# First pair of a fused SwiGLU product: eight plain block products in place of seven combined ones, and its operands prepared by one vector engine in two-chunk operations

## The chip, the cores and the metric

The kernel runs on one core of one Trainium2 chip. The metric is the device time of one execution in microseconds (us). Before the change the median of three runs is 1951.01 us (1949.31 to 1956.21).

A core has five engines with an instruction queue each: PE (TensorE: matmuls, which write PSUM banks), DVE (VectorE), ACT (ScalarE), POOL (GpSimd) and SP, which here only issues DMAs. They run side by side and wait for each other through counting semaphores.

## The reference

One layer of a decoder for 1024 prompt tokens and 32 sample tokens (1056 columns together): two attention branches, their merge with a residual, then a feed-forward and a gated per-layer embedding. The change lies where the merge ends and the feed-forward begins:

```python
def ffn_and_ple(x, p, g_ffn, w_gu, w_down, g_ple, w_ple_gate, w_ple_proj):
    gu = rmsnorm(x, g_ffn) @ w_gu                # 1024 -> 2 * 2816: gate and up
    x = x + (jax.nn.silu(gu[..., :D_FF]) * gu[..., D_FF:]) @ w_down
    gate = jax.nn.sigmoid(rmsnorm(x, g_ple) @ w_ple_gate)
    return x + gate * (p.astype(x.dtype) @ w_ple_proj)
```

All is float32.

## The kernel before

The order of the work is written out by hand, engine by engine; no scheduler moves anything. Activations lie transposed in SBUF: the residual `XR` has 8 chunks of 128 channels (k = 0 to 7) by 1056 token columns. PE takes a float32 product as three products of rounded parts: an operand is split into a high part (a cast, on ACT) and a low part (operand minus high part, on DVE or POOL), and high x high, low x high and high x low are accumulated. So each operand has to be cast and subtracted before PE can use it.

**Pairs.** `w_gu` is worked in 22 pairs (`PAIRS`), each of 128 gate columns and the 128 up columns that belong to them. For a pair, gate and up by the upper and lower four channel chunks give four weight blocks a11, a12, a21, a22 (4 x 128 columns each); two halves of the token columns by the same two channel halves give four activation blocks b11, b12, b21, b22 (4 chunks x 528 columns). The kernel multiplies these 2 x 2 blocks by seven products instead of eight (f = 0 to 6), the Strassen-Winograd form: weight sums s2, s3 and others (`weight_form`) against activation sums t1 to t4 (t3 = b22 - b12, t1 = b12 - b11, t2 = t3 + b11, t4 = b21 - t2). Each product is done in two steps s of 264 columns, 12 matmuls each (4 chunks x 3 parts), so a pair has 168 matmuls (`form_product`, L2577 to L2600). DVE adds the seven results up (v6, c11 and so on, L2096 to L2147), ACT applies silu, and the hidden rows `hst` go out to memory. The activation forms are the same for all 22 pairs and are built once; the weight forms are new for each pair: SP loads two 512 KB blocks (`load_hidden`, L954), POOL makes the sums, ACT the high parts (`high_weight`, L1593) and POOL the low parts (L1244 to L1262), into one buffer per form.

**The start of this stage.** While PE computes the output projection and then 24 small products of the per-layer embedding (`pjs`, u = 0 to 23, which leave through three SBUF slots and a store each), the weight forms of pair 0 are made by DVE in advance (L2022, L2040). When the root mean square of the residual is known (`rv_done`), DVE scales the chunks (`normed5`, L2061) and the sums and splits begin, chunk by chunk (528 columns): DVE makes t3, t2, t4 and the low parts of t2, t3, t4; POOL makes t1 and the low parts of b11, b21, b12/t1 and b22 (L1229 to L1242); ACT makes all high parts between its copies of the small products (L1638 to L1655). PE waits per form and chunk (`xf_lo[f]`) and works f = 0, 1, ... of pair 0 as they come; the load of pair 1's weights waits until t2 is made and t3 is split, since its buffer lies over t3 (L983).

The functions that the change touches:

Of the kernel before, what the change touches and what calls it, by code (L numbers as in the profile page):

```python
# [49 lines left out]
def program(nc, a, o):  # L50

    ctx = ExitStack()
    with ctx:
# [231 lines left out]
        rawG = at("rawG", after[0], [P, KC, P])  # L285
        assert t_base - KC * P * 4 >= after[1]
# [344 lines left out]
        HIGHS = [(f, i) for i in range(4) for f in (0, 2, 3)] + [(f, i) for f in (1, 4, 6, 5) for i in range(4)]  # L631

        def half(k, h):
            return XR[:, k, :].rearrange("p (t h i) -> p h t i", t=NT, h=2)[:, h]
# [3 lines left out]

        def b11(i):
            return half(i, 0)  # L640

        def b12(i):
            return half(i, 1)

        def b21(i):
            return half(4 + i, 0)

        def b22(i):
            return half(4 + i, 1)
# [31 lines left out]

        EVENTS = [("v6", 0), ("v6", 1), ("c11", 0), ("c11", 1), ("v7", 0), ("v7", 1), ("u2", 0), ("w", 0), ("u2", 1), ("w", 1),
                  ("u1", 0), ("u1", 1), ("g2", 0), ("g2", 1)]

        def event(n, what, s):
            return 14 * n + EVENTS.index((what, s)) + 1

        def projected(eng, u):

            if u < 8:  # L690
                eng.wait_ge(pj_outd, u + 1)
            else:
                eng.wait_ge(pj_outa, u - 7)
# [14 lines left out]
        def _(sp):  # L708
# [250 lines left out]
            def store_hidden(n):  # L959
# [3 lines left out]
                for h in range(2):  # L963
                    sp.dma_start(rows[:, h], thirds(hst[n % 2][:, h])).then_inc(hf_st[n % 2], 16)
# [17 lines left out]
            sp.wait_ge(t2_done, 4)  # L982
            sp.wait_ge(xf_lo[3], 4)  # L983
            load_hidden(1)
            for n in range(2, PAIRS):
                sp.wait_ge(wf_lo, 7 * (n - 1))
                load_hidden(n)
                store_hidden(n - 2)

            def load_down(n):  # L990
                t, k, j = n // NFF, n % NFF, n % 3
                if n == 0:
                    sp.wait_ge(wf_lo, 7 * PAIRS)
# [62 lines left out]
        def _(pool):  # L1056
# [232 lines left out]
        def _(act):  # L1289
# [303 lines left out]
            def high_weight(n, f):  # L1593
                act.wait_ge(ra_ld[n % 2], 32 * (n // 2 + 1))
                if f in (1, 3, 4):
                    act.wait_ge(ws_done, 4 * n + 3)
                if f == 6:
                    act.wait_ge(ws_done, 4 * n + 4)
                if n:
                    act.wait_ge(p_mm, 14 * (n - 1) + 2 * f + 2)  # L1600
                nc.scalar.copy(wfh[:, f].rearrange("p (k n) -> p k n", k=4), weight_form(n, f)).then_inc(wf_hi, 1)  # L1601

            for c in range(KC):
# [11 lines left out]
                for f in {4: (0, 1, 2), 5: (3, 4), 6: (5, 6)}.get(c, ()):  # L1615
# [1078 lines left out]
```

## Time and profile before

| | before |
|---|---|
| median of three runs | 1951.01 us (1949.31 to 1956.21) |
| profiled execution: span, first to last instruction | 1948.9 us |
| PE busy | 1858.2 us (95%) |
| DVE, POOL, ACT busy | 943.0, 846.3, 701.8 us (48%, 43%, 36%) |
| chain that ended last | PE 83%, DVE 8%, issue 3%, ACT 3%, POOL 2% |

The profile shows one execution; its own device time is not given apart from the span, which lies 2.1 us under the median of the runs. Busy shares are averages over stages. Tiles are called by the program's names: `XR` the residual, `xfh` and `xfl` high and low parts of the activation forms, `wfh` and `wfl` those of the weight forms, `rawA` and `rawG` loaded weights, `pjs` the small products on their way out, `pair` and `bank` PSUM.

### The profile page before, as it was taken

To read this page: it belongs to the slowest core of one execution; us is meant where nothing else is said; L and a number is where in the kernel's file an instruction comes from. 1 tells how busy PE (TensorE), PEld (TensorE's weight loads), DVE (VectorE), ACT (ScalarE), POOL (GpSimd) and SP (SyncE) were. 2 spreads that over 40 slices of the span, in tenths; PEclk is the share of its full clock that TensorE was granted. 3 is DMA by queue.
4 is the path that set the end of the run, shared out by engine and by line. 5 is a ranking of instruction groups with operands and counts; after the bars stand their busy time and mean duration, and the time that the engine had idled before them with its cause. 6 is when DMAs were issued, how large, how long until landed. Compare 5 with 4: busy or idle time off the path is not lost.

```text
span 1948.9 us, 29847 instructions
## 1 busy us (share of the span) xinstructions
PE 1858.2 (95%) x11901; PEld 1751.1 (90%) x11901; DVE 943.0 (48%) x1347; ACT 701.8 (36%) x1154; POOL 846.3 (43%) x545
## 2 busy tenths in 40 slices
PE   5999999999899999989999899999999989999999
PEld 3687899999888889869999789999999989999998
DVE  3350035545365565016633774444444455774864
ACT  4521133323544453126322533333233324542542
POOL 2221112212323231123455687677676637881840
PEclk8999999999999999989999989999999989999999
DMA  6122515433534445564352223223232176662622
GB/s 182 38 78 74 172 56 167 141 116 95 150 89 121 106 143 178 215 231 170 123 162 77 101 77 92 73 66 99 67 86 80 48 247 212 206 214 89 204 71 92
DMA packets 215223, 243.96 MB, mean 125 GB/s; under 512 B 25435, under 2 KB 178847, under 8 KB 215091
## 3 DMA queue, kind: packets, MB, share of 16 engines
q1 hardware_dynamic: 200748, 224.43, 37.4%
q10 hardware_dynamic: 13318, 17.57, 2.5%
q8 instruction: 90, 1.47, 0.3%
q14 instruction: 43, 0.34, 0.1%
q0 software_dynamic: 1024, 0.13, 0.1%
HBM read 186.68 MB, written 55.42 MB: 124 GB/s over the span
## 4 chain that ended last, share of the span: by engine, by line
PE 83%; DVE 8%; issue 3%; ACT 3%; POOL 2%; DMA 1%; SPq 1%; ACTq 1%; DVEq 0%; POOLq 0%
PE pair L2598 17%; PE bank L2272 16%; PE pair L2620 9%; PE bank L2506 7%; PE bank L2598 6%; PE pair L2506 5%; PE bank L2223 5%; PE pair L2397 3%; PE bank L2620 3%; PE pair L2223 2%; PE pair L2382 2%; DVE dd L1863 1%; PE pair L2202 1%; PE pair L2370 1%; DVE xfl L2067 1%
## 5 line engine op out<-in xcount | busy, mean ns | idle before, releaser
L2598 PE MATMUL pair<-xfh,wfh 128*128 128x264 f32 x920 | 265.4, 288 | 7.2 <-DVE xfl L2067 7.2
L2272 PE MATMUL bank<-acth,fwh 128*128 128x352 f32 x768 | 264.3, 344 | 2.9 <-DVE nrow L1875 1.8
L2598 PE MATMUL pair<-xfl,wfh 128*128 128x264 f32 x920 | 263.7, 287 | 0.0
L2598 PE MATMUL pair<-xfh,wfl 128*128 128x264 f32 x920 | 263.5, 286 | 0.0
L1070 POOL TENSOR_TENSOR fwl<-fraw,fwh 128x1024 fp32r<-128x1024 f32 x32 | 77.2, 2412 | 411.6 <-ACT fwh L1336 411.6
L2272 PE MATMUL bank<-acth,fwl 128*128 128x352 f32 x768 | 252.0, 328 | 0.0
L2272 PE MATMUL bank<-actl,fwh 128*128 128x352 f32 x768 | 251.9, 328 | 0.0
L1276 POOL TENSOR_TENSOR wdl<-wdr,wdh 128x1024 fp32r<-128x1024 f32 x66 | 164.7, 2499 | 114.6 <-ACT wdh L1703 113.8
L1258 POOL TENSOR_TENSOR wfl<-rawA,wfh 128x512 fp32r<-128x512 f32 x105 | 140.9, 1343 | 113.0 <-ACT wfh L1601 113.0
L2177 DVE TENSOR_TENSOR hbl<-hbr,hbh 128x352 fp32r<-128x352 f32 x66 | 147.5, 2239 | 84.0 <-ACT hbh L1705 84.0
L2598 PEld LDWEIGHTS pair<-xfh,wfh 128*128 128x128 f32 x920 | 175.5, 191 | 9.4 <-DVE xfl L2067 6.5
L2598 PEld LDWEIGHTS pair<-xfh,wfl 128*128 128x128 f32 x920 | 176.0, 191 | 0.0
L2598 PEld LDWEIGHTS pair<-xfl,wfh 128*128 128x128 f32 x920 | 175.7, 191 | 0.0
L2272 PEld LDWEIGHTS bank<-acth,fwh 128*128 128x128 f32 x768 | 149.0, 194 | 9.4 <-issue 4.2
L2272 PEld LDWEIGHTS bank<-actl,fwh 128*128 128x128 f32 x768 | 149.3, 194 | 1.7
L2272 PEld LDWEIGHTS bank<-acth,fwl 128*128 128x128 f32 x768 | 148.6, 193 | 0.0
L2620 PE MATMUL pair<-hbh,wdh 128*128 128x352 f32 x396 | 129.6, 327 | 10.4 <-POOL wdl L1276 5.7
L2620 PE MATMUL pair<-hbh,wdl 128*128 128x352 f32 x396 | 129.4, 327 | 0.0
L2620 PE MATMUL pair<-hbl,wdh 128*128 128x352 f32 x396 | 128.8, 325 | 0.0
L1703 ACT CAST wdh<-wdr 128x1024 fp32r<-128x1024 f32 x66 | 69.2, 1049 | 145.6 <-PE pair L2620 136.4
L1601 ACT CAST wfh<-rawA 128x512 fp32r<-128x512 f32 x107 | 66.2, 618 | 142.4 <-PE pair L2598 108.0
L2598 PE MATMUL bank<-xfh,wfh 128*128 128x264 f32 x312 | 89.7, 287 | 6.2 <-POOL xfl L1231 5.4
(421 smaller groups left out, 4675.1 us busy)
## 6 DMA issues: line engine op xcount, KB each, us to landing
wdr<-in_w_down SPq DMA_DIRECT2D x66, 512.0 KB, 3.9
rawA<-in_w_gu SPq DMA_DIRECT2D x43, 512.0 KB, 5.6
fraw<-in_w_in SPq DMA_DIRECT2D x32, 512.0 KB, 4.9
kvg<-in_cache_kv SPq DMA_DIRECT2D x32, 512.0 KB, 8.8
scratch_zT<-fout ACTq DMA_DIRECT2D x24, 528.0 KB, 3.4
scratch_hf<-hst SPq DMA_DIRECT2D x44, 264.0 KB, 3.2
hbr<-scratch_hf SPq DMA_DIRECT2D x66, 176.0 KB, 3.9
gs<-scratch_zT SPq DMA_DIRECT2D x16, 528.0 KB, 3.7
```

The lines of the kernel that those rows point to most:

```text
L1070: nc.gpsimd.tensor_tensor(fwl[j][:], fraw[j][:], fwh[j][:].bitcast(F32), ALU.subtract).then_inc(f_lo, 1)
L1258: nc.gpsimd.tensor_tensor(wfl[:, f].rearrange("p (k n) -> p k n", k=4), weight_form(n, f), wfh[:, f].rearrange("p (k n) -> p k n", k=4).bi ...
L1276: nc.gpsimd.tensor_tensor(wdl[n % 3][:], wdr[n % 3][:], wdh[n % 3][:].bitcast(F32), ALU.subtract).then_inc(wd_lo, 1)
L1601: nc.scalar.copy(wfh[:, f].rearrange("p (k n) -> p k n", k=4), weight_form(n, f)).then_inc(wf_hi, 1)
L1703: nc.scalar.copy(wdh[n % 3][:], wdr[n % 3][:]).then_inc(wd_hi, 1)
L2177: nc.vector.tensor_tensor(hbl[n % 3][:], hbr[n % 3][:], hbh[n % 3][:].bitcast(F32), ALU.subtract).then_inc(hb_lo, 1)
L2223: ins = nc.tensor.matmul(BANK[u % 3][0:rows, :], x[:, k, i * P:i * P + rows], w[:, q % 2, k, :], start=n == 0, stop=n == 3 * KC - 1)
L2272: ins = nc.tensor.matmul(BANK[u % 2][:, 0:TW], w[j][:, k, :], x[:, k, cut(t)], start=m == 0, stop=m == 3 * KC - 1)
L2397: ins = nc.tensor.matmul(pC[:, m * 256 + skip:(m + 1) * 256], vf[:, j, :], pt[:, base + j * 256 + skip:base + (j + 1) * 256], start=j == 0 ...
L2506: ins = nc.tensor.matmul(out, w[i](k), x[j](k), start=n == 0, stop=n == total - 1)
L2598: ins = nc.tensor.matmul(out, w[i][:, f, k * P:(k + 1) * P], x[j][f][:, k, sub(s)], start=k == 0 and (i, j) == (0, 0), stop=k == 3 and (i, ...
L2620: ins = nc.tensor.matmul(bank_down(c), (wdh, wdl)[i][n % 3][:, c * P:(c + 1) * P], (hbh, hbl)[j][n % 3][:], start=k == 0 and (i, j) == (0, ...
```

## The change

Pair 0 no longer uses the seven combined products. Its gate and up columns are computed by plain blocks: four outputs (token half h, gate or up) in two column steps each, and each sums two blocks (`first_product`): 8 products of 24 matmuls, 192 in all. They need b11, b21, b12 and b22 but no sum, and only the four plain weight blocks, which are kept in form buffers 3 to 6; buffers 0 to 2 are free for pair 1 from the start. The hidden rows of pair 0 are silu(gate) x up straight from PSUM (`silu_first`, `hidden_first`) into a buffer that lies over `rawA0`, so pair 2's load now waits for pair 0's store.

All sums and low parts of the activations go to DVE, in operations of two chunks (1056 columns) instead of one; POOL has none. ACT's casts take two chunks as well. DVE copies 5 of the small products instead of 8, ACT 19 instead of 16, in groups of 3, 3, 3, 3, 3 and 4 with one cast behind each. The rest renumbers counts, since pair 0 now has 4 weight forms and 8 products. Cut to its core:

```diff
-                    sp.dma_start(rows[:, h], thirds(hst[n % 2][:, h])).then_inc(hf_st[n % 2], 16)
+                    sp.dma_start(rows[:, h], thirds((hst[n % 2] if n else hst0)[:, h])).then_inc(hf_st[n % 2], 16)
...
-            sp.wait_ge(t2_done, 4)
-            sp.wait_ge(xf_lo[3], 4)
+            sp.wait_ge(t2_done, 2)
+            sp.wait_ge(xf_lo[3], 2)
             load_hidden(1)
-            for n in range(2, PAIRS):
-                sp.wait_ge(wf_lo, 7 * (n - 1))
+            store_hidden(0)
+            sp.wait_ge(hf_st[0], 32)
+            load_hidden(2)
+            for n in range(3, PAIRS):
+                sp.wait_ge(wf_lo, weights_before(n - 1))
                 load_hidden(n)
                 store_hidden(n - 2)
...
-            for i in range(4):
-                pool.wait_ge(t3_done, i + 1)
-                nc.gpsimd.tensor_tensor(b12(i), b12(i), b11(i), ALU.subtract).then_inc(t1_done, 1)
-                low_form(0, i, b11)
-            for i in range(4):
-                low_form(2, i, b21)
-            for i in range(4):
-                low_form(4, i, b12)
-            for i in range(4):
-                low_form(6, i, b22)
...
                 if n == 1:
                     for j in range(3):
                         pool.wait_ge(pj_st[j], 16 * KC)
+                    low_weight(1, 0)
...
+            out = PJ_DVE
+            for count, (x, m) in zip((3, 3, 3, 3, 3, 4), HIGHS):
+                for u in range(out, out + count):
                     proj_out(u)
-                act.wait_ge(xnorm, 2 * i + 2)
-                high_form(0, i, b11)
-                high_form(2, i, b21)
-                act.wait_ge(t3_done, i + 1)
-                nc.scalar.copy(xfh[3][:, i], t3x[:, i]).then_inc(xf_hi, 1)
-            for i in range(4):
-                act.wait_ge(t2_done, i + 1)
-                high_form(1, i, b11)
...
+                out += count
+                high_form(x, m)
+            high_form("t3", 0)
+            high_form("t3", 1)
+            high_form("b22", 0)
+            high_form("b22", 1)
+            silu_first(0, v6, g1_done)
+            high_form("t2", 0)
+            high_form("t2", 1)
+            high_weight(1, 0)
+            high_form("t4", 0)
+            high_form("t4", 1)
+            silu_first(1, v7, sl2_done)
+            high_weight(1, 1)
+            high_weight(1, 2)
+            high_form("t1", 0)
+            high_form("t1", 1)
+            for f in range(3, 7):
+                high_weight(1, f)
+            for n in range(1, PAIRS):
...
-                    a11, a12, a21, a22 = blocks_of(0)
-                    dve.wait_ge(ra_ld[0], 32)
-                    nc.vector.tensor_tensor(weight_form(0, 3), a11, a21, ALU.subtract).then_inc(ws_done, 1)
-                    dve.wait_ge(ws_done, 1)
-                    nc.vector.tensor_tensor(a21, a21, a22, ALU.add).then_inc(ws_done, 1)
-                    dve.wait_ge(ws_done, 2)
-                    nc.vector.tensor_tensor(weight_form(0, 1), a21, a11, ALU.subtract).then_inc(ws_done, 1)
-                low_weights({5: (0, 1, 2), 6: (3, 4), 7: (5, 6)}.get(c, ()))
+                low_weights({5: (0, 1), 6: (2,), 7: (3,)}.get(c, ()))
...
-            for i in range(4):
-                normed5(i)
-                normed5(4 + i)
-                dve.wait_ge(xnorm, 2 * i + 2)
-                nc.vector.tensor_tensor(t3(i), b22(i), b12(i), ALU.subtract).then_inc(t3_done, 1)
-            for i in range(4):
-                dve.wait_ge(t1_done, i + 1)
-                dve.wait_ge(xf_lo[0], i + 1)
-                nc.vector.tensor_tensor(b11(i), t3(i), b11(i), ALU.add).then_inc(t2_done, 1)
-            for i in range(4):
-                low_form(1, i, b11)
-            for i in range(4):
-                low_form(3, i, t3)
-
...
+            for k in range(4):
+                normed5(k)
+            for m in range(2):
+                normed5(4 + m)
+                low_form("b11", m)
+            for m in range(2):
+                normed5(6 + m)
+            for x in ("b21", "b12"):
+                for m in range(2):
+                    low_form(x, m)
+            dve.wait_ge(xnorm, KC)
+            for m in range(2):
+                nc.vector.tensor_tensor(x_form("t3", m), x_form("b22", m), x_form("b12", m), ALU.subtract).then_inc(t3_done, 1)
+            for x in ("t3", "b22"):
+                for m in range(2):
+                    low_form(x, m)
+            for m in range(2):
+                dve.wait_ge(xf_lo[4], m + 1)
+                dve.wait_ge(t3_done, m + 1)
+                nc.vector.tensor_tensor(x_form("t1", m), x_form("b12", m), x_form("b11", m), ALU.subtract).then_inc(t1_done, 1)
+            for m in range(2):
+                dve.wait_ge(xf_lo[0], m + 1)
+                dve.wait_ge(t1_done, m + 1)
+                nc.vector.tensor_tensor(x_form("t2", m), x_form("t3", m), x_form("b11", m), ALU.add).then_inc(t2_done, 1)
+            for m in range(2):
+                low_form("t2", m)
+            hidden_first(0, v6, g1_done, h1_done)
+            for m in range(2):
+                dve.wait_ge(xf_lo[2], m + 1)
+                nc.vector.tensor_tensor(x_form("t4", m), x_form("b21", m), x_form("t2", m), ALU.subtract).then_inc(t4_done, 1)
+            for m in range(2):
+                low_form("t4", m)
+            hidden_first(1, v7, sl2_done, h2_done)
+            for m in range(2):
+                low_form("t1", m)
+            dve.wait_ge(xf_lo[4], 4)
+            dve.wait_ge(xf_lo[1], 2)
...
+                    if n == 1 and s == 0 and k == 0:
+                        pe.wait_ge(xf_lo[f], 4 if f == 4 else 2)
...
+            def first_product(h, up, s):
+                q = 4 * h + 2 * up + s
+                if q == 0:
+                    pe.wait_ge(rv_done, NT)
+                if q in (1, 2, 3, 5):
+                    projected(pe, NT * KC - (0, 3, 2, 1, 0, 4)[q])
+                out = bank_first(h, up, s)
+                for j in range(2):
+                    x, slot = FORM[("b11", "b21", "b12", "b22")[2 * h + j]], 3 + 2 * up + j
+                    for k in range(4):
+                        if q % 4 == 0 and k % 2 == 0:
+                            pe.wait_ge(xf_lo[x], k // 2 + 1)
+                        if h == 0 and s == 0 and k == 0:
+                            pe.wait_ge(wf_lo, 2 * up + j + 1)
+                        for a, b in ((wfh, xfh), (wfh, xfl), (wfl, xfh)):
+                            ins = nc.tensor.matmul(out, a[:, slot, k * P:(k + 1) * P], b[x][:, k, sub(s)],
+                                                   start=(j, k) == (0, 0) and (a, b) == (wfh, xfh), stop=(j, k) == (1, 3) and a is wfl)
+                ins.then_inc(p_mm, 1)
+
+            for h in range(2):
+                for up in range(2):
+                    for s in range(2):
+                        first_product(h, up, s)
+            for n in range(1, PAIRS):
```

In the order of the instructions, three places matter. First DVE, from the last copies of small products to the sums (`x2` is a row that repeats; `xfl_183` is the low part of b11, `_187` of b21, `_191` of b12 and later t1, `_189` of t3, `_195` of b22, `_185` of t2). Before:

```order
L2057 COPY pjs<-bank 128x352 x2
L2062 SCALAR_TENSOR_TENSOR XR<-XR,gv,rvB 128x1056 x2
L2076 TENSOR_TENSOR t3x<-XR 128x528
...
L2080 TENSOR_TENSOR XR<-t3x,XR 128x3x176 x4
L2067 TENSOR_TENSOR xfl_185<-XR,xfh_184 128x528 x4
L2067 TENSOR_TENSOR xfl_189<-t3x,xfh_188 128x528 x4
```

and now:

```order
L2072 COPY pjs<-pair 128x352
L2077 SCALAR_TENSOR_TENSOR XR<-XR,gv,rvB 128x1056 x5
L2082 TENSOR_TENSOR xfl_183<-XR,xfh_182 128x1056
...
L2082 TENSOR_TENSOR xfl_187<-XR,xfh_186 128x1056 x2
L2082 TENSOR_TENSOR xfl_191<-XR,xfh_190 128x1056 x2
L2102 TENSOR_TENSOR t3x<-XR 128x1056 x2
L2082 TENSOR_TENSOR xfl_189<-t3x,xfh_188 128x1056 x2
L2082 TENSOR_TENSOR xfl_195<-XR,xfh_194 128x1056 x2
L2109 TENSOR_TENSOR XR<-XR 128x6x176 x2
L2113 TENSOR_TENSOR XR<-t3x,XR 128x6x176 x2
L2082 TENSOR_TENSOR xfl_185<-XR,xfh_184 128x1056 x2
```

The low parts of the plain blocks stand ahead of the sums, and t1 (L2109), which was POOL's, is DVE's.

Second ACT, behind the last cast of b12. Before, behind the last small product:

```order
L1634 CAST xfh_184<-XR 128x528 x4
L1664 COPY s_206<-bank 128x264 x2
L1634 CAST xfh_190<-XR 128x528 x4
L1634 CAST xfh_194<-XR 128x528 x4
L1634 CAST xfh_192<-XR 128x528 x4
L1601 CAST wfh<-rawA_198 128x512
L1601 CAST wfh<-sx 128x512
```

and now:

```order
L1653 CAST xfh_184<-XR 128x1056 x2
L1607 CAST wfh<-rawA_198 128x512
L1653 CAST xfh_192<-XR 128x1056 x2
L1658 ACTIVATE v_209<-pair 128x264 x2
L1607 CAST wfh<-sx 128x512
L1607 CAST wfh<-rawA_198 128x512
L1653 CAST xfh_190<-XR 128x1056 x2
L1607 CAST wfh<-sx 128x512
L1607 CAST wfh<-rawA_198 128x512 x3
```

Pair 1's first weight cast (`rawA_198`) stands between the casts of t2 (`xfh_184`) and t4 (`xfh_192`), and t1's casts (`xfh_190`) behind its third.

Third POOL, behind its sums for the mean square. Before:

```order
L1219 TENSOR_TENSOR rv_177<-rv_177,tmp 128x352
L1235 TENSOR_TENSOR XR<-XR 128x3x176
L1231 TENSOR_TENSOR xfl_183<-XR,xfh_182 128x528
...
L1231 TENSOR_TENSOR xfl_187<-XR,xfh_186 128x528 x4
L1231 TENSOR_TENSOR xfl_191<-XR,xfh_190 128x528 x4
L1231 TENSOR_TENSOR xfl_195<-XR,xfh_194 128x528 x4
L1251 TENSOR_TENSOR sx<-rawA_198 128x512
```

and now:

```order
L1233 TENSOR_TENSOR rv_177<-rv_177,tmp 128x352
L1245 TENSOR_TENSOR wfl<-rawA_198,wfh 128x512
L1257 TENSOR_TENSOR sx<-rawA_198 128x512
L1259 TENSOR_TENSOR rawA_198<-rawA_198 128x512
L1261 TENSOR_TENSOR sx<-rawA_198 128x512
L1245 TENSOR_TENSOR wfl<-sx,wfh 128x512
```

POOL goes from the mean square straight to pair 1's weights, and splits the first plain block ahead of the three sums.

## Rows read from the trace of the kernel before

**Rows 1.** Windows: stretch, length; busy us (instructions) PE, PEld, DVE, ACT, POOL; PEclk, DMA.
```profile
1080.00:1100.00 20.00, 20.00 (x122) 19.36 (x121) 15.31 (x15) 12.58 (x25) 8.18 (x5) 1.00 0.51 179
1100.00:1110.00 10.00, 4.65 (x29) 3.96 (x27) 9.93 (x8) 6.39 (x13) 8.71 (x5) 0.89 0.34 117
1110.00:1120.00 10.00, 5.93 (x24) 4.93 (x24) 10.00 (x6) 6.51 (x13) 10.00 (x7) 0.67 0.01 2
1120.00:1130.00 10.00, 9.86 (x64) 9.86 (x65) 10.00 (x9) 0.64 (x1) 10.00 (x7) 0.76 0.14 41
1130.00:1140.00 10.00, 6.09 (x36) 4.98 (x34) 9.97 (x10) 4.64 (x8) 8.58 (x6) 0.75 0.67 169
1140.00:1150.00 10.00, 10.00 (x63) 10.00 (x64) 7.58 (x14) 4.21 (x10) 9.41 (x8) 0.74 0.01 2
1180.00:1560.00 380.00, 380.00 (x3132) 380.00 (x3132) 172.78 (x337) 118.35 (x242) 264.97 (x203) 1.00 0.27 75
```

**Rows 2.** Timeline of PE: start, duration, engine, line, tiles, [idle before, releaser].
```profile
1102.72 0.32 PE L2506 MATMUL bank<-pTh,pjl 128*128 128x352 f32 x1
...
1110.87 0.59 PE L2598 MATMUL bank<-xfh,wfh 128*128 128x264 f32 x1 [3.43 <-POOL xfl L1231]
1111.26 0.42 PE L2598 MATMUL bank<-xfl,wfh 128*128 128x264 f32 x1
...
1114.12 0.42 PE L2598 MATMUL bank<-xfh,wfl 128*128 128x264 f32 x1
...
1139.98 0.59 PE L2598 MATMUL pair<-xfh,wfh 128*128 128x264 f32 x1 [0.67 <-DVE xfl L2067]
...
1145.36 0.29 PE L2598 MATMUL pair<-xfh,wfh 128*128 128x264 f32 x1
...
1147.18 0.28 PE L2598 MATMUL pair<-xfh,wfh 128*128 128x264 f32 x1
...
1167.57 0.28 PE L2598 MATMUL pair<-xfh,wfh 128*128 128x264 f32 x1
```

**Rows 3.** Timeline of DVE at the start of the stage.
```profile
1084.89 0.53 DVE L2057 COPY pjs<-pair 128x352 f32<-128x352 f32 x1 [0.43 <-PE pair L2506]
...
1088.21 2.54 DVE L2062 SCALAR_TENSOR_TENSOR XR<-XR,gv,rvB 128x1056 f32<-128x1056 f32 x2
1090.78 0.71 DVE L2076 TENSOR_TENSOR t3x<-XR 128x528 f32<-128x528 f32 x1
...
1095.07 1.71 DVE L2076 TENSOR_TENSOR t3x<-XR 128x528 f32<-128x528 f32 x1
```

**Rows 4.** One line of DVE (PSUM operand): count, min/median/max ns.
```profile
L2105 DVE TENSOR_TENSOR v<-s,pair x32: 416/429/433, 1127.0 to 1540.7; 128x264 f32<-128x264 f32 x32
```

**Rows 5.** Timeline of ACT.
```profile
1084.85 1.27 ACT L1626 ACTIVATE rvB<-rv 128x352 f32<-128x352 f32 x3
...
1093.55 0.81 ACT L1631 COPY pjs<-pair 128x352 f32<-128x352 f32 x2
...
1095.96 0.46 ACT L1631 COPY pjs<-bank 128x352 f32<-128x352 f32 x1 [1.05 <-DMA scratch_pjT<-pjs]
1096.31 1.17 ACT L1634 CAST xfh<-XR 128x528 fp32r<-128x528 f32 x2
```

**Rows 6.** Timeline of POOL, weight forms of pair 1.
```profile
1133.00 1.27 POOL L1251 TENSOR_TENSOR sx<-rawA 128x512 f32<-128x512 f32 x1 [1.26 <-DMA rawA<-in_w_gu]
1134.35 1.62 POOL L1253 TENSOR_TENSOR rawA<-rawA 128x512 f32<-128x512 f32 x1
...
1139.32 1.75 POOL L1258 TENSOR_TENSOR wfl<-sx,wfh 128x512 fp32r<-128x512 f32 x1
1141.03 1.28 POOL L1258 TENSOR_TENSOR wfl<-rawA,wfh 128x512 fp32r<-128x512 f32 x1
```

**Rows 7.** Timeline of SP's queue, weight loads of pairs 1 and 2.
```profile
1127.12 3.87 SPq L957 DMA_DIRECT2D rawA<-in_w_gu  x4
```

**Rows 8.** Line of all weight loads (L957): time from issue to landing.
```profile
DMA to landing us min/median/max: 4.0/5.7/7.7
```

More of the change, by code:

```diff
@@ L630, in program, with weights_before, products_before, x_form @@
         PAIRS, STEPS = NFF, NT * NFF
-        HIGHS = [(f, i) for i in range(4) for f in (0, 2, 3)] + [(f, i) for f in (1, 4, 6, 5) for i in range(4)]
-        def half(k, h):
-            return XR[:, k, :].rearrange("p (t h i) -> p h t i", t=NT, h=2)[:, h]
+        HIGHS = [(x, m) for x in ("b11", "b21", "b12", "t3", "b22", "t2", "t4", "t1") for m in range(2)]
+        FORM = {"b11": 0, "t2": 1, "b21": 2, "t3": 3, "b12": 4, "t1": 4, "t4": 5, "b22": 6}
+        PJ_DVE = 5
+        def weights_before(n):
+            return 7 * n - 3 if n else 0
+        def products_before(n):
+            return 14 * n - 6 if n else 0
+        def x_form(x, m):
+            if x == "t3":
+                return t3x[:, 2 * m:2 * m + 2].rearrange("p k (t i) -> p k t i", t=NT)
+            first, h = {"b11": (0, 0), "t2": (0, 0), "b12": (0, 1), "t1": (0, 1), "b21": (4, 0), "t4": (4, 0), "b22": (4, 1)}[x]
+            return XR[:, first + 2 * m:first + 2 * m + 2, :].rearrange("p k (t h i) -> p h k t i", t=NT, h=2)[:, h]
+        def split_form(buf, x, m):
+            return buf[FORM[x]][:, 2 * m:2 * m + 2].rearrange("p k (t i) -> p k t i", t=NT)
         def thirds(x):
             return x.rearrange("p (t i) -> p t i", t=NT)
[L639 to L649, printed above, removed]
         def blocks_of(n):
@@ L1614, in _ @@
                     act.wait_ge(pj_lo, 2)
[L1615 removed]
+                for f in {4: (0, 1), 5: (2,), 6: (3,)}.get(c, ()):
                     high_weight(0, f)
@@ L1644, in _, with high_form @@
-            for i in range(4):
-                act.wait_ge(t2_done, i + 1)
-                high_form(1, i, b11)
-            def rest_of_forms():
-                for i in range(4):
-                    act.wait_ge(t1_done, i + 1)
-                    high_form(4, i, b12)
-                for i in range(4):
-                    high_form(6, i, b22)
-                for i in range(4):
-                    act.wait_ge(t4_done, i + 1)
-                    high_form(5, i, b21)
-            for n in range(PAIRS):
-                at_p = 14 * n + 1
+            def high_form(x, m):
+                if x in ("b11", "b12"):
+                    act.wait_ge(xnorm, 2 * m + 2)
+                elif x in ("b21", "b22"):
+                    act.wait_ge(xnorm, 2 * m + 6)
+                elif x == "t3":
+                    act.wait_ge(t3_done, m + 1)
+                elif x == "t2":
+                    act.wait_ge(t2_done, m + 1)
+                elif x == "t4":
+                    act.wait_ge(t4_done, m + 1)
+                else:
+                    act.wait_ge(t1_done, m + 1)
+                    act.wait_ge(p_mm, 8)
+                nc.scalar.copy(split_form(xfh, x, m), x_form(x, m)).then_inc(xf_hi, 1)
@@ new lines, in hidden_first @@
+            def hidden_first(h, gate, gate_done, done):
+                for s in range(2):
+                    dve.wait_ge(p_mm, 4 * h + s + 3)
+                    dve.wait_ge(gate_done, s + 1)
+                    nc.vector.tensor_tensor(hst0[:, h, sub(s)], gate[:, s], bank_first(h, 1, s), ALU.mult).then_inc(done, 1)
+            for k in range(4):
[5 more added lines that the diff above has]
+                normed5(6 + m)
@@ L2115, in _ @@
                     nc.vector.tensor_tensor(sg1[:, s], s1[:, s], bank_p(n, 2, s), ALU.add).then_inc(ev_done, 1)
-                if n == 0:
-                    for i in range(4):
-                        low_form(5, i, b21)
                 for s in range(2):
```

132 lines of the change are left out of this document (60 added, 72 removed).

## The prediction

> **What bounds the kernel now.** I read the windows around the change first, then the timeline of PE at their edges, then DVE, ACT, POOL and SP in the same stretch. In the windows the reader is to look at PE busy and PEclk together: PE is full up to 1100 and again from 1140, and for the 380 us behind 1180 it is busy 380.00 at clock 1.00 [rows 1]. Between 1100 and 1150 it is idle 5.35 + 4.07 + 0.14 + 3.91 = 13.5 us, and its clock is 0.67 to 0.89 [rows 1]. In the same windows DVE is busy 9.93, 10.00, 10.00 and 9.97 of 10 us and POOL 8.71, 10.00, 10.00 and 8.58 [rows 1]: the forms are being made, and PE waits for them.
>
> The edges in time: the last of the small products starts at 1102.72 and ends at 1103.0, pair 1 starts at 1147.18 and pair 2 at 1167.57 [rows 2]. Pair 1 runs without a wait, so a matmul takes (1167.57 - 1147.18) / 168 = 0.1214 us at full clock. Pair 0's 168 are then worth 20.4 us and stand in 44.2. From 1167.57 on PE sets the pace and the same 20 pairs follow in both kernels, so I compute when pair 2 starts in the new one; the difference is the gain. After an idle of 3.43 us PE restarts at half rate: from 1111.26 to 1114.12 there are 13 steps, 0.220 us each, the level of 1.2 GHz against 2.4 [rows 2]. Half rate lasted 3.4 us from 1110.87, and 5.4 us from 1139.98, where PE stopped waiting, to 1145.36 [rows 2].
>
> **DVE's price.** A normed chunk (1056 columns, two SBUF inputs) costs 2.54 / 2 = 1.27 us, and a sum of 528 columns 0.71, while POOL is idle; the same sum costs 1.71 a few us later, when POOL works beside it [rows 3]. In the new kernel POOL has nothing from the mean square until pair 1's weights arrive, so the quiet price holds for almost all of it. A two-chunk sum or split is not in this trace. The normed chunk of the same length says 1.27; a slope through 264 columns (0.43 [rows 4]) and 528 (0.71) says 1.28, less some overlap between neighbours; two contended singles say 3.42. I take 1.25 and keep 3.42 for a rival.
>
> **Up to t2.** The root mean square is ready when ACT's last exponential ends, 1084.85 + 1.27 = 1086.1 [rows 5]; DVE's fifth and now last copy ends at 1085.4 [rows 3], so it starts 2.1 us before the 1088.21 of now. Eight normed chunks and the two splits of b11 that stand among them take it to 1086.1 + 10 x 1.27 = 1098.8. ACT follows: a two-chunk cast costs as much as two singles, 1.17 at most [rows 5], so b21's second cast ends at 1100.0. Then the copies of small products bind. A slot is free again 1.96 us after its copy ended: copy 12 ends at 1093.55 + 0.45 = 1094.0, and copy 15 waits for that store until 1095.96 [rows 5]. Copies 17, 20 and 23 share a slot: 17 ends at 1100.5, 20 at 1100.5 + 1.96 + 0.45 = 1102.9, 23 at 1105.3, and the second cast of b12 stands behind it: 1106.4. DVE has been waiting for it for some 3 us. From there it has 11 operations to the end of t2 (one split of b12, two t3, four splits of t3 and b22, two t1, two t2): 1106.4 + 11 x 1.25 = 1120.1.
>
> **Pair 0 on PE.** The small products end at 1103.0 as now, since the same round trip of stores paces them. PE can go on at once: b11 and b21 are split by 1101.5. It has 192 matmuls, 24 more than before (2.9 us): 1103.1 + 192 x 0.1214 = 1126.4. The latest operand is b22, needed at 1103.1 + 108 x 0.1214 = 1116.2 and 0.7 later; it is the sixth and seventh of DVE's 11 operations. The cover is 1.7 to 2.3 us (its halves come at 1113.9 and 1115.1); beyond it every us of DVE or ACT costs PE one.
>
> **Pair 1's weights.** The load is issued when t2 is done, 1120.1 (t3 is split by then), and not at 1127.12 as now [rows 7]. Now it lands at 1133.0 [rows 6], 5.9 us after the issue; the line says 4.0 to 7.7, median 5.7 [rows 8]. I take 5.9: 1126.0. Behind the waiting cast of the first block on ACT stand t4's casts and pair 0's second silu; who waits for those is DVE, not PE. Then cast 0.6 (half a two-chunk one), POOL's split 1.28: form 0 is ready at 1127.9, and PE has waited 1.5 us. Form 1 needs three sums, a cast and a split more. POOL's operations cost 1.27 or 1.28 in quiet and 1.62 to 1.75 beside DVE's splits [rows 6]; DVE's two splits of t4 fall just here. 0.6 + 1.28 + (1.27 + 2 x 1.62) + 0.6 + 1.75 and 0.1 of handovers make 8.9: form 1 at 1134.9. All quiet it is 7.7; if each of the two splits of t4 held POOL for its full 1.25, 10.2. I stay with 8.9, nearest to the rows.
>
> The rows show a split and a POOL sum stretching each other by parts (1.28 to 1.62 here). The Trainium skill ("SBUF — State Buffer", section "Who interferes with whom") says of a DVE instruction with two SBUF inputs beside a GpSimd one that reads SBUF that whoever comes second fully blocks. By that rule long DVE operations are bad neighbours, which speaks against two-chunk ones: form 1 would come at 10.2 instead of 8.9 and the sum below would be 1939.1. The 0.35 us seen is about half of the 0.63 that a 528-column operation would block for, so the trace agrees with the direction, not with the full length.
>
> Form 0's 24 matmuls run from 1127.9 to 1130.8, PE idles 4.1 us, and form 1 starts at 1134.9. From there POOL needs at most 1.75 us a form and PE 2.9, so no later weight is late. The other operands: t1's low part, with DVE beside POOL, comes by about 1142, and PE asks for it (form 4) at about 1145.6. DVE's additions wait behind that split, but form 5 is the first to need one. Pair 2: its load now waits for pair 0's store, which waits for pair 0's last hidden row, about 1133 (two operations of 0.43, PSUM operand [rows 4]). With the longest landing of the loads for store and load, 1133 + 2 x 7.7 = 1148.4, plus three sums and a split, 5.1: 1153.5. It is hidden, narrowly at that bound. ACT stands at that load too, with pair 1's silu behind it; nobody needs that before pair 2.
>
> **The sum.** Form 1 at 1134.9; 144 matmuls of 0.1214, 17.5; after 4.1 us of idle 20 of them at 0.220, between the two durations seen, 20 x 0.099 = 2.0. Pair 2 starts at 1154.4 instead of 1167.6: 13.2 us earlier. The removed pieces outside (four sums and three splits of pair 0's weights on DVE before 1080) lie beside a full PE and are worth nothing; were that cover gone, they would give about 0.7 each. The profiled span, 1948.9, lies 2.1 under the median, and what is outside the span does not change, so I take the 13.2 off the median: 1951.0 - 13.2 = 1937.8.
>
> Bounds of the unknown: landing at 4.0 (-1.9), quiet weights (-1.2), no half rate (-2.0) and 1.19 for a two-chunk operation (-1.3) give 1931.4. Landing at 7.7 (+1.8), blocked weights (+1.3), half rate for 5.4 us (24 matmuls, +0.4) and 2 us lost to a late b22 give 1943.3.
>
> **Rivals.**
> - *No real stall in pair 1.* Early landing and quiet POOL bring form 1 near 1131.5, with PE's gap under 2 us and full clock. Against it: two waits in a row, and t4's splits lie in the way. 1931 to 1934.
> - *A second stall.* All four splits that DVE still has (t4, t1) hold POOL, 7.7 + 4 x 1.25 = 12.7 instead of 8.9, and PE falls to half rate once more (+2.4): 1937.8 + 3.8 + 2.4 = 1944.0. For it: half rate came back several times in the stretch of now. Against it: t1's casts come behind the weights' casts, too late to hold form 1. That ACT's copies and casts set the pace, so that "DVE alone" is not what happens, ends in the same place: 3 us later everywhere is 1941.
> - *The slow price is DVE's own.* If the 1.71 is not POOL's doing but that of the strided operands or of ACT, every two-chunk operation costs 3.42. On the path to t2 lie 13 of them (two splits of b11 and the 11): 13 x 2.17 = 28 us, and the load, form 1 and pair 2 move with them: 1937.8 + 28 = 1966. It decides from 13.2 / 13 = 1.0 us too much per operation, 2.25 each. Against it: 0.71 and 1.71 are the same instruction on the same operands, before and after POOL's first operation.
>
> **How the numbers follow.** Forecast 0.62, no real stall 0.16, second stall or ACT's pace 0.18, slow DVE 0.04. The forecast's own range is 1934 to 1941. The 8-in-10 range takes in the bounds on both sides: 1931 to 1945. A measurement of this kernel can tell about 0.5%, 9.8 us, from no change, so faster means under 1941.2: the first two cases, 0.78. The third lies within 0.5%: 0.18. Slower: 0.04.
>
> **What will show it.** In the new profile: splits and sums of 1056 columns at 1.2 to 1.3 us while POOL is idle; PE without a gap from the small products through all 192 matmuls, ending near 1126; the load of pair 1 issued near 1120; one gap of about 4 us between forms 0 and 1 of pair 1, with 0.22 us per matmul behind it; pair 2 starting near 1154 and PE full from there. Wrong would be: two-chunk operations over 2 us, a PE wait for b22 inside pair 0, a gap in pair 2 (its load behind the store), or an end earlier by much more or less than pair 2's start.

## The result, and the profile after

The changed kernel takes 1939.84 us (median of 4 runs, 1938.48 to 1942.11), the kernel before 1952.48 in the same comparison (4 runs): ratio 0.994, 95% interval 0.9928 to 0.9953, 12.6 us less. The forecast was 1937.8.

The profiled run took 1942.11 us, span 1940.4. Code that the change doesn't touch moves from run to run: over the ten profiles of this document what lies ahead of the changed stretch ends between 1078.4 and 1081.9 us, and what lies behind it takes 371.1 to 376.4. So I compare a stretch inside the span, with the same two ends in every kernel: from the start of DVE's first copy of a small product to the start of the last gate-and-up matmul (the last of pair 21). The two rows are in the timelines, of before:

```profile
1079.28 0.52 DVE L2057 COPY pjs<-pair 128x352 f32<-128x352 f32 x1 [0.44 <-PE pair L2506]
...
1575.32 0.28 PE L2598 MATMUL pair<-xfh,wfl 128*128 128x264 f32 x1
```

and of after:

```profile
1081.42 0.52 DVE L2072 COPY pjs<-pair 128x352 f32<-128x352 f32 x1 [0.44 <-PE pair L2539]
...
1564.05 0.28 PE L2626 MATMUL pair<-xfh,wfl 128*128 128x264 f32 x1
```

That is 496.04 us before and 482.63 after, 13.4 less; 13.2 was forecast. After's run came to the stretch 2.14 us later than before's: subtract 2.14 from a time below to set it beside a time of the prediction.

The windows of after (columns as in [rows 1]) show the holes of [rows 1] closed up to 1120, with POOL at rest. A small one (0.85 us) is left between 1120 and 1130, and one large one between 1130 and 1140, with the clock down to 0.85:

```profile
1100.00:1110.00 10.00, 10.00 (x74) 9.95 (x73) 6.35 (x6) 5.91 (x10) 0.00 (x0) 1.00 0.46 157
1110.00:1120.00 10.00, 10.00 (x84) 10.00 (x84) 10.00 (x10) 6.31 (x8) 0.00 (x0) 1.00 0.00 0
1120.00:1130.00 10.00, 9.15 (x75) 8.94 (x74) 7.32 (x8) 4.55 (x6) 1.85 (x2) 1.00 0.40 107
1130.00:1140.00 10.00, 5.29 (x34) 5.08 (x34) 5.98 (x6) 5.13 (x9) 8.98 (x6) 0.85 0.35 107
1140.00:1150.00 10.00, 10.00 (x83) 10.00 (x82) 5.19 (x9) 1.80 (x5) 9.70 (x8) 0.98 0.40 110
...
1180.00:1560.00 380.00, 380.00 (x3133) 380.00 (x3132) 170.52 (x336) 116.02 (x237) 258.34 (x198) 1.00 0.28 77
```

The waits of PE from 1083 to 1175 (total, times, longest) are two, both for POOL's lower halves of pair 1's weights, none inside pair 0:

```profile
PE bank L2626 <- POOL wfl L1245: 4.7, 1, 4.7
PE pair L2626 <- POOL wfl L1245: 0.8, 1, 0.8
```

DVE's timeline answers to [rows 3]. A two-chunk operation is 1.25 or 2.42 for two; the brackets are its waits for ACT's casts; in the last two rows, splits beside POOL, two take 3.82 and 4.43:

```profile
1094.44 1.25 DVE L2082 TENSOR_TENSOR xfl<-XR,xfh 128x1056 fp32r<-128x1056 f32 x1
...
1103.73 1.26 DVE L2082 TENSOR_TENSOR xfl<-XR,xfh 128x1056 fp32r<-128x1056 f32 x1 [0.77 <-ACT xfh L1653]
1107.87 1.26 DVE L2082 TENSOR_TENSOR xfl<-XR,xfh 128x1056 fp32r<-128x1056 f32 x1 [2.88 <-ACT xfh L1653]
...
1118.47 2.42 DVE L2113 TENSOR_TENSOR XR<-t3x,XR 128x1056 f32<-128x1056 f32 x2
...
1128.99 3.82 DVE L2082 TENSOR_TENSOR xfl<-XR,xfh 128x1056 fp32r<-128x1056 f32 x2 [2.68 <-ACT xfh L1653]
...
1137.51 4.43 DVE L2082 TENSOR_TENSOR xfl<-XR,xfh 128x1056 fp32r<-128x1056 f32 x2 [4.02 <-ACT xfh L1653]
```

The chain of waits (start, length, what) holds the rest: a store that ACT's last copy waits for, the cast behind that copy, the load issued at 1120.91 ([rows 7]: 1127.12), POOL's sums at 2.27 and 2.17 ([rows 6]: 1.27 and 1.62), and form 1, whose 24 matmuls take 4.52 where 24 at full clock take 2.92:

```profile
1104.46 1.86 DMA scratch_pjT<-pjs
...
1106.41 0.45 ACT pjs L1637
1106.86 0.98 ACT xfh L1653
...
1120.91 0.38 SPq L968
1121.30 0.04 issue
1121.34 5.99 DMA rawA<-in_w_gu
...
1129.43 2.27 POOL sx L1257
1131.70 0.07 issue
1131.77 2.17 POOL rawA L1259
...
1137.38 4.52 PE bank L2626 x24
...
1150.64 2.92 PE bank L2626 x24
```

### The profile page after: what moved, and what is told of

It reads as the page before. It is cut to its first block, busy times and chain, and to the rows that moved or that the text cites. A ratio compares the mean times of both kernels' runs of the same rounds, so it can differ in the third digit from the quotient of the medians.

```text
span 1940.4 us, 29821 instructions
## 1 busy us (share of the span) xinstructions
PE 1851.6 (95%) x11925; PEld 1746.7 (90%) x11925; DVE 917.1 (47%) x1323; ACT 700.6 (36%) x1140; POOL 808.1 (42%) x525
## 4 chain that ended last, share of the span: by engine, by line
PE 80%; DVE 8%; ACT 3%; issue 3%; DMA 2%; POOL 2%; SPq 1%; ACTq 1%; DVEq 0%; POOLq 0%
PE pair L2626 16%; PE bank L2305 15%; PE pair L2671 8%; PE bank L2539 7%; PE bank L2626 6%; PE pair L2539 5%; PE bank L2256 5%; PE pair L2430 3%; PE bank L2671 3%; PE pair L2256 2%; PE pair L2415 2%; DVE dd L1887 1%; PE pair L2235 1%; DMA wdr<-in_w_down 1%; PE pair L2403 1%
## 5 line engine op out<-in xcount | busy, mean ns | idle before, releaser
L2626 PE MATMUL pair<-xfh,wfh 128*128 128x264 f32 x880 | 250.4, 285 | 0.8 <-POOL wfl L1245 0.8
L2626 PE MATMUL pair<-xfh,wfl 128*128 128x264 f32 x880 | 249.7, 284 | 0.0
L2626 PE MATMUL pair<-xfl,wfh 128*128 128x264 f32 x880 | 249.7, 284 | 0.0
L2626 PEld LDWEIGHTS pair<-xfh,wfh 128*128 128x128 f32 x880 | 165.4, 188 | 1.1 <-POOL wfl L1245 1.1
L2626 PEld LDWEIGHTS pair<-xfh,wfl 128*128 128x128 f32 x880 | 165.7, 188 | 0.0
L2626 PEld LDWEIGHTS pair<-xfl,wfh 128*128 128x128 f32 x880 | 165.4, 188 | 0.0
L2626 PE MATMUL bank<-xfh,wfh 128*128 128x264 f32 x296 | 84.9, 287 | 4.7 <-POOL wfl L1245 4.7
```

The costliest lines, as they stand in the source:

```text
L2626: ins = nc.tensor.matmul(out, w[i][:, f, k * P:(k + 1) * P], x[j][f][:, k, sub(s)], start=k == 0 and (i, j) == (0, 0), stop=k == 3 and (i, ...
```

## The experiments

Theory: the gain is DVE at its quiet price because POOL rests, plus a pair 0 whose operands are no sums; what is left is the chain t2, load, POOL's sums. Rivals: one of the two parts is the whole gain; DVE's price comes from form or operands; clock and gap have other causes. "Stretch" is the interval defined above.

| kernel | median us (runs) | ratio to before, 95% | stretch us | against before |
|---|---|---|---|---|
| before | 1952.5 / 1951.9 / 1950.4 | | 496.04 | |
| changed | 1939.84 (4) | 0.994, 0.9928 to 0.9953 | 482.63 | -13.4 |
| e1 seven forms, DVE alone | 1942.86 (5) | 0.9951, 0.9937 to 0.9965 | 486.95 | -9.1 |
| e2 plain products, shared | 1946.02 (8) | 0.9968, 0.9957 to 0.9978 | 489.66 | -6.4 |
| e3 POOL kept busy | 1949.79 (1) | | 495.66 | -0.4 |
| e4 fillers | 1933.22 (1) | | 481.37 | -14.7 |
| e5 early load | 1935.39 (5) | 0.9921, 0.9907 to 0.9936 | 478.19 | -17.9 |
| e6 cast first | 1934.24 (5) | 0.9917, 0.9903 to 0.9930 | 479.19 | -16.9 |
| e7 both | 1930.58 (4) | 0.9894, 0.9879 to 0.9910 | 476.08 | -20.0 |
| e8 one-chunk | 1939.31 (4) | 0.9935, 0.9916 to 0.9954 | 483.20 | -12.8 |

The three times of before belong to the changed kernel, to e1 to e4, and to e5 to e8. The stretch is read from one profiled execution per kernel. Set against the before of their own comparison, the medians give -12.6 for the changed kernel and -9.0, -5.9, -2.1, -18.7, -15.0, -16.2, -19.8 and -11.1 for e1 to e8: within 3 us of the last column, 4 for e4, which like e3 is one run. So neighbours in the table (e5 and e6) can't be put in order by it.

**e1: seven forms kept, DVE alone**

```diff
 # POOL
-for i in range(4):
-    pool.wait_ge(t3_done, i + 1)
-    nc.gpsimd.tensor_tensor(b12(i), b12(i), b11(i), ALU.subtract).then_inc(t1_done, 1)
-    low_form(0, i, b11)
...
 # DVE, after t3
+for i in range(4):
+    dve.wait_ge(t3_done, i + 1)
+    nc.vector.tensor_tensor(b12(i), b12(i), b11(i), ALU.subtract).then_inc(t1_done, 1)
+    low_form(0, i, b11)
...
```

> The kernel before with one part of the change alone: pair 0 keeps its seven products of block sums and its one-chunk operations, but GpSimd's 20 sums and splits of this stage go to DVE, so that GpSimd is idle until pair 1's weights arrive. Theory (the gain is DVE at its quiet price, and the plain products only say where TensorE may begin): one-chunk operations of 0.65 to 0.75 us instead of 1.7, t2 done near 1108 and the split of t3 near 1116 instead of 1127, so pair 1's weights are there by 1122; pair 0 ends near 1136, pair 2 starts near 1156 instead of 1167.6, and the time is 1936 to 1944, close to the changed kernel. Rival (the gain comes from TensorE beginning on blocks that are no sums): the sums still stand ahead of four of seven forms, pair 0 ends no more than 4 us earlier than before, and the time is 1946 to 1951.

DVE's timeline, SP's load, and PE's waits from 1078 to 1178:

```profile
1107.66 0.71 DVE L2052 TENSOR_TENSOR xfl<-XR,xfh 128x528 fp32r<-128x528 f32 x1 [0.24 <-ACT xfh L1619]
1108.29 2.56 DVE L2069 TENSOR_TENSOR XR<-t3x,XR 128x528 f32<-128x528 f32 x4
1110.77 5.03 DVE L2052 TENSOR_TENSOR xfl<-XR,xfh 128x528 fp32r<-128x528 f32 x8
```

```profile
1118.35 3.84 SPq L957 DMA_DIRECT2D rawA<-in_w_gu  x4
```

```profile
PE pair L2593 <- DVE xfl L2052: 6.3, 5, 2.5
PE bank L2593 <- DVE xfl L2052: 1.3, 2, 0.9
```

The same one-chunk instructions that took 1.71 [rows 3] take 0.62 to 0.70, the load comes at 1118.35, and 9.1 of 13.4 us are won without one plain product. PE still waits for DVE's lower halves (7.6 us in seven waits), which the plain products spare it. The theory's time came out; its rival fell.

**e2: plain products, the work shared**

```diff
 # POOL
+for x in ("b11", "b21", "b12"):
+    for m in range(2):
+        low_plain(x, m)
+for m in range(2):
+    low_plain("b22", m)
+for m in range(2):
+    nc.gpsimd.tensor_tensor(x_form("t1", m), x_form("b12", m), x_form("b11", m), ALU.subtract).then_inc(t1_done, 1)
 # DVE: the same operations removed
```

> The changed kernel with the other part alone: plain products and two-chunk operations stay, but GpSimd makes the lower halves of b11, b21, b12, b22 and t1's difference (10 of the 18 two-chunk operations) beside DVE, as before the change. Theory: both engines pay, about 3.4 us for a two-chunk operation of GpSimd and 2 to 3 for one of DVE; b22's lower half is ready near 1119 where TensorE wants it near 1115, so pair 0 has 2 to 4 us of idle time, GpSimd is free for pair 1's weights only near 1126 and the load comes near 1120; time 1941 to 1947. Rival A (plain products are the gain): within 2 us of the changed kernel, 1938 to 1942. Rival B (only DVE alone gains): back at the time before, 1949 or more.

DVE's and POOL's timelines, and PE's waits for pair 1's weights:

```profile
1102.58 6.87 DVE L2110 TENSOR_TENSOR t3x<-XR 128x1056 f32<-128x1056 f32 x2
...
1123.62 4.60 DVE L2116 TENSOR_TENSOR XR<-t3x,XR 128x1056 f32<-128x1056 f32 x2 [7.27 <-POOL XR L1255]
```

```profile
1101.26 19.83 POOL L1245 TENSOR_TENSOR xfl<-XR,xfh 128x1056 fp32r<-128x1056 f32 x6 [2.30 <-ACT xfh L1667]
```

```profile
PE pair L2629 <- POOL wfl L1259: 5.2, 1, 5.2
PE bank L2629 <- POOL wfl L1259: 2.3, 1, 2.3
```

The time is in the theory's range, the way to it is another. Pair 0 waited for nothing of POOL's; DVE waited 7.27 us for POOL's t1, so t2 and the load came late (load 1128.25, not 1120), and PE waited 5.2 and 2.3 us for pair 1's weights, and 2.3 before pair 0, among the small products, for a copy of ACT's. DVE paid more than in e3 (2.3): 3.4 us for a two-chunk sum of t3, beside POOL's two-chunk splits, which took 3.3 each. Plain products, together with the two-chunk casts and the copies that went to ACT (neither was tested by itself), are worth 6.4 of 13.4 us. The two parts alone sum to 15.5 where both give 13.4: they cover a little of the same waits.

**e3: the company by itself**

```diff
 # POOL, before pair 1's weights
+for k in range(16):
+    nc.gpsimd.tensor_tensor(wfl[:, 0], wfl[:, 1].bitcast(F32), wfl[:, 2].bitcast(F32), ALU.subtract).then_inc(spare2, 1)
+    pool.wait_ge(spare2, k + 4)
```

> The changed kernel plus 3 memsets and 16 idle subtractions of 512 columns on GpSimd (their results are overwritten later), run while DVE makes the sums and splits of the stage; DVE's work is unchanged. It measures the price of the company by itself. Theory: GpSimd's 1.28 us becomes 2.2 to 2.3, DVE's two-chunk split 1.25 becomes 1.9 to 2.4, so the 11 operations from b12's split to t2 take 7 to 12 us longer, TensorE gets gaps in pair 0 and the time is 6 to 12 us above the changed kernel. Rival (the prices of before came from one-chunk operations or from their operands, not from the company): DVE's operations stay at 1.25 and the time does not move by more than 2 us.

POOL's row of the 16, DVE beside it and, in the last row, DVE after POOL was done at 1125.4:

```profile
1089.43 35.95 POOL L1249 TENSOR_TENSOR wfl<-wfl 128x512 fp32r<-128x512 f32 x16
```

```profile
1112.82 4.62 DVE L2111 TENSOR_TENSOR t3x<-XR 128x1056 f32<-128x1056 f32 x2
1117.36 4.61 DVE L2091 TENSOR_TENSOR xfl<-t3x,xfh 128x1056 fp32r<-128x1056 f32 x2
...
1128.76 2.41 DVE L2122 TENSOR_TENSOR XR<-t3x,XR 128x1056 f32<-128x1056 f32 x2
```

Nothing of DVE's, ACT's or PE's work changed, and 13.0 of 13.4 us are gone again (one run; its time is 10.0 above the changed kernel's, in the theory's range). A two-chunk operation takes 2.3 us with company and 1.2 without; POOL's 35.95 / 16 = 2.25 against 1.28. Both engines then finish one operation per 2.25 to 2.3 us. The load came at 1131.2, after POOL was free: it was DVE's price that delayed it. The rival fell.

**e4: fillers in the gap**

```diff
 for s in range(2):
+    if (n, f, s) == (1, 0, 1):
+        pe.wait_ge(h1_done, 1)
+        for k in range(36):
+            nc.tensor.matmul(bank_p(1, 1, 0), wfh[:, 0, k % 4 * P:(k % 4 + 1) * P], xfh[0][:, k % 4, sub(0)], start=True, stop=True)
     form_product(n, f, s)
```

> The changed kernel plus 36 matmuls on operands at hand, between the two halves of form 0 of pair 1, into the bank that form 1 overwrites: they fill the 4.7 us for which TensorE waits for GpSimd there, and the real work is unchanged. Theory (the half-rate stretch after the gap is the clock falling because TensorE stood idle): the granted clock stays at 1.00 through 1130 to 1150, the 24 matmuls of form 1 take 2.92 us instead of 4.52, and pair 2 starts about 1.6 us earlier than in the changed kernel, if the fillers end before the weights are there. Rival (the clock falls there whatever TensorE does): the granted clock is 0.85 there again and form 1 takes 4.5 us. The time itself would move by under 2 us, so the profile decides.

A window, and the chain of waits:

```profile
1130.00:1140.00 10.00, 9.59 (x79) 9.37 (x78) 5.83 (x7) 5.83 (x10) 9.06 (x6) 1.00 0.57 161
```

```profile
1134.72 3.19 PE bank L2626 x24
1137.91 8.74 PE pair L2626 x72
```

The clock stays at 1.00 and form 1 takes 3.19 instead of 4.52 (2.92 was expected; its steps are 0.12 us, the full rate, and what is left is the restart after a wait of 0.4). The stretch is 1.3 us shorter; the rest of this one run's 1933.22 lies in code that is the same (it came to the stretch 2.7 us earlier and took 5.2 less behind it). The half rate came from the gap.

**e5: load of pair 1 early**

```diff
-rawA = [..., at("rawA1", t_base - 4 * KC * P * 4, [P, 2, KC, P])]
+rawA = [..., at("rawA1", late + FSZ, [P, 2, KC, P])]
...
-sp.wait_ge(t2_done, 2)
-sp.wait_ge(xf_lo[3], 2)
 load_hidden(1)
```

(The places of one lower-half buffer and of some buffers of the down stage, and the turns of ACT and POOL at these weights, are changed to match.)

> The changed kernel with pair 1's weights loaded early: the second weight buffer moves to where nothing is read any more once the small products are stored, so that its load no longer waits for t2 (about 1106 instead of 1121), and GpSimd and ScalarE take these weights up at once. Theory (what is left of the stage's idle time is the chain t2, load, GpSimd's sums): the weights land near 1112, GpSimd's three sums run beside DVE's splits at 2.2 to 2.3 us each and cost DVE some 5 to 7 us, t2's lower half comes near 1129, just in time for form 1; TensorE's 5.5 us of waits and the 1.6 us at half rate go, and the time is 1932 to 1936. Rival A (the company decides): DVE falls so far behind that form 1 waits for t2's lower half until 1133 or later, and at most 2 us are won: 1938 or more. Rival B (the load only hid another bound, the sums of b's that form 4 and 5 want): a gap of the same size comes later in pair 1, 1938 to 1941.

PE's waits, and DVE beside POOL's early sums:

```profile
PE pair L2623 <- POOL wfl L1243: 2.5, 2, 1.4
```

```profile
1112.12 4.63 DVE L2079 TENSOR_TENSOR xfl<-XR,xfh 128x1056 fp32r<-128x1056 f32 x2
1116.67 4.61 DVE L2106 TENSOR_TENSOR XR<-XR 128x1056 f32<-128x1056 f32 x2
```

Of the 5.5 us of waits, 2.5 are left, at later weights and at full clock: 1.4 in pair 1, and 1.1 at the first matmul of pair 2, whose load waits for pair 0's store. DVE pays about 1.1 us for each of four operations beside POOL, as foreseen. The stretch is 4.4 us shorter than the changed kernel's, and the time is in the theory's range, with a small part of rival B.

**e6: b12's second cast ahead of the last four copies**

```diff
-for count, (x, m) in zip((3, 3, 3, 3, 3, 4), HIGHS):
+for count, (x, m) in zip((3, 3, 3, 3, 3, 0), HIGHS):
...
     high_form(x, m)
+for u in range(out, NT * KC):
+    proj_out(u)
```

> The changed kernel with ScalarE's second cast of b12 ahead of its last four copies of small products, instead of behind them; the same work otherwise. Theory (DVE's 2.9 us of waiting at that cast comes from the copies, which wait for a store's round trip): the wait goes, t2, the load and both weight forms come 2 to 3 us earlier, the last copy is at most 1 us later and still ahead of TensorE's second product; 1936.5 to 1938.5. Rival (the copies, and the banks they free, are what TensorE needs there): pair 0 gets a gap of 1 us or more, and the time stays within 1 us of the changed kernel, 1939 to 1941.

DVE's timeline (both splits of b12 in one row, no wait between), and PE's waits:

```profile
1102.47 2.43 DVE L2084 TENSOR_TENSOR xfl<-XR,xfh 128x1056 fp32r<-128x1056 f32 x2 [0.77 <-ACT xfh L1653]
```

```profile
PE bank L2628 <- POOL wfl L1245: 2.2, 1, 2.2
```

The 2.88 us went, the load came 3.0 us earlier in the stretch, and of PE's waits 2.2 are left. It gave more than I expected, 3.4 us of the stretch: from the load's issue to POOL's first split it took 6.5 us instead of 7.2, and form 0's wait went altogether. The time, 1934.24, lies below the theory's range; 2.1 of the 5.6 us to the changed kernel's 1939.84 are the two comparisons (their times of before differ as much). The wait of 2.2 us still cost the clock: PE restarted at 0.12 us a step, went on at 0.22 from 1134.07, and form 1 took 4.43 us.

**e7: both**

> Both edits together: weights of pair 1 loaded early, and b12's second cast ahead of the last copies. Theory: the cast's 2.9 us are DVE's, and with the early load DVE is what decides, so t2's lower half comes 2 to 3 us earlier than with the early load alone and no wait of TensorE above 1 us is left between the first product of pair 0 and the end of pair 1: 1931 to 1935, the fastest of all. Rival (the two repair the same wait, so that one is enough): the time of the early load alone within 1 us.

PE's waits from the small products to 1175, and the window:

```profile
PE pair L2625 <- POOL wfl L1243: 0.6, 1, 0.6
```

```profile
1130.00:1140.00 10.00, 10.00 (x85) 10.00 (x84) 8.08 (x12) 6.22 (x11) 5.00 (x4) 1.00 0.27 82
```

1930.58 us, the fastest of all and just under the theory's range: the stretch is 6.6 us shorter than the changed kernel's and 20.0 shorter than before's. PE is full through the gap. The 0.6 us that is left stands at 1150.08, at the first matmul of pair 2. The chain of waits leads from there back to pair 2's load and to pair 0's store, which it waits for: that is the next thing to move. The rival (one edit is enough) fell: with the early load alone it is 1935.4, with the cast alone 1934.2.

**e8: one-chunk operations**

```diff
-nc.vector.tensor_tensor(split_form(xfl, x, m), x_form(x, m), ...)
+nc.vector.tensor_tensor(split_form(xfl, x, m)[:, 0], x_form(x, m)[:, 0], ...)
+nc.vector.tensor_tensor(split_form(xfl, x, m)[:, 1], x_form(x, m)[:, 1], ...)
```

> The changed kernel with DVE's sums and lower halves as one-chunk operations again (36 of 528 columns in place of 18 of 1056); ScalarE's casts stay at two chunks. Theory (the price goes by columns once DVE is alone): two operations at 0.62 to 0.65 us take what one took at 1.22 to 1.25, and the time is that of the changed kernel within 2 us, 1938 to 1942. Rival (the two-chunk form saves a fixed part of each operation): each pair of halves costs 0.3 us or more in addition, t2 comes 3 us later or more and the time is 1943 to 1946.

DVE's timeline, and POOL's sum beside such splits:

```profile
1109.16 0.70 DVE L2083 TENSOR_TENSOR xfl<-XR,xfh 128x528 fp32r<-128x528 f32 x1
1109.78 0.70 DVE L2103 TENSOR_TENSOR t3x<-XR 128x528 f32<-128x528 f32 x1
```

```profile
1131.00 1.75 POOL L1257 TENSOR_TENSOR sx<-rawA 128x512 f32<-128x512 f32 x1
```

One starts 0.62 us after the other, two cost 1.24 where one two-chunk operation costs 1.21 to 1.25. The load came 0.9 us later in the stretch, and the time is in the theory's range: the two-chunk form by itself gives nothing that can be told from the spread here.

## Why the prediction was right

All times on before's clock (2.14 subtracted).

- *DVE's price, 1.25.* Measured 1.21 to 1.26 alone. That POOL's rest makes it so is shown by e1 and e3. The rival's 3.42 with company depends on the company: it is 2.3 beside POOL's 512 columns (e3), and 3.4 only beside POOL's 1056 (e2).
- *Up to t2, 1120.1.* Normed chunks and b11's splits ended at 1098.4 (1098.8 forecast), the copy behind the store's round trip at 1104.7 (1105.3), DVE waited 2.88 (3), t2 was done at 1118.8: 1.3 early, 0.7 of it at the cast. e6 shows that the round trip made that wait.
- *Pair 0, 1126.4 without a gap.* It ran from 1102.9 to 1126.3, no gap. b22's lower half was there 2 us before PE wanted it.
- *Form 0, 1127.9 and 1.5 us of waiting.* 1127.3 and 0.8; load to landing took 6.4 (5.9), which gave back part of t2's lead.
- *Form 1, 1134.9, from a chain of 8.9.* This term was mis-sized: the chain took 1137.34 - 1127.34 = 10.0, form 1 came at 1135.2, PE idled 4.7 (4.1). The three sums took 2.27, 2.17 and 1.27 where I had 1.27 and twice 1.62 (1.2 more), the times between operations came to 0.5 where I had 0.1, and the last split ran quiet, 1.28 where I had 1.75. I had priced POOL beside a split by 1.62 [rows 6], which is POOL beside a one-chunk split; beside a two-chunk one it took 2.17 to 2.31, and e8, with one-chunk splits, shows 1.62 to 1.75 again. The rule of the Trainium skill ("SBUF — State Buffer", section "Who interferes with whom") had made it 10.2, by holding POOL for 1.25 at each of two splits; the trace agrees with it here: POOL's first sum began 0.4 us after DVE's first split, and if it waited that split out and then took its quiet 1.28 it would end at 1131.5; it ended at 1131.7. But the two sums were held 1.0 and 0.9, not 1.25, so that 10.2 and 10.0 lie so close is in part chance. So is the forecast's own fit: form 0 was 0.6 early, form 1 0.3 late and the half rate 0.4 less, which nearly cancel.
- *Half rate, 2.0.* 4.52 - 2.92 = 1.6 (12 steps at 0.22 where I had 20); e4 shows the gap as its cause and wins 1.3 of it.
- *Pair 2, 1154.4.* From form 1's end and 120 matmuls of 0.1214: 1154.3. Its load behind pair 0's store stayed hidden: the first split of its weights ended at 1150.1. The gain of 13.2 us was 13.4 in the stretch and 12.6 in the medians. Of the 2.0 us between 1937.8 and 1939.84, 1.5 is the median of before (1951.0 in the three runs that I took it from, 1952.5 in the comparison).
- *Rivals.* "No real stall" needed a quiet POOL and a gap under 2 us: the gap was 4.7. "A second stall" didn't come: t1's splits (4.43 for two) fell behind form 1. "The price is DVE's own" fell with e1 and e3.

## What to carry to other kernels

Before two engines share a string of elementwise work, measure one operation of each with and without the other beside it: here sharing made both so slow that one engine alone was faster. When a gain is worked out to the next event that is late (t2, load, sums), that event is the next edit: moving one load and one cast took 6.6 us more off the stretch. Compare by a stretch inside the span when other code varies by 3 to 5 us.

## What the runs showed of the hardware that I had not expected

Beside POOL operations of 512 or 528 columns the price of company is nearly the same for a short and a long DVE operation: 0.62 became about 1.7 [rows 3], 1.25 became 2.3, about 1.05 each. Beside POOL's 1056 columns (e2) 1.25 became 2.8 to 3.4, so it grows with the length of the other engine's operation. POOL's 512-column operation went from 1.28 to 1.62 to 1.75 beside one-chunk operations and to 2.25 beside two-chunk ones. This fits two engines that take turns, one operation each (in e3 both finish one per 2.3 us); the turns themselves are not in the trace, so that is argued, not shown. One row does not fit. In e1 POOL's first sum of pair 1 took 3.30 beside four one-chunk sums of DVE that kept their quiet price:

```profile
1123.82 2.56 DVE L2084 TENSOR_TENSOR XR<-XR 128x528 f32<-128x528 f32 x4
```

```profile
1124.21 3.30 POOL L1236 TENSOR_TENSOR sx<-rawA 128x512 f32<-128x512 f32 x1 [41.81 <-DMA rawA<-in_w_gu]
```

There POOL stood for all four; why is open.

Where sharing can't be avoided, longer DVE operations cost DVE less for the same columns, and POOL pays for it: t4's splits beside POOL took 6.1 us as four one-chunk operations (e8) and 3.82 as two two-chunk ones (changed kernel), while the chain from the weights' landing to form 1 took 9.3 and 10.0.
